# Moving the w_ada units two splits earlier, and reordering ScalarE and VectorE in the attention steps

### What does this kernel compute?

```python
def hybrid_layer(x, c_act, ...):
    mod = (c_act @ w_ada + b_ada)[:, None, :]                 # 1024 x 6144
    sh1, sc1, g1, sh2, sc2, g2 = jnp.split(mod, 6, axis=-1)
    h = rmsnorm(x, norm1_w) * (1 + sc1) + sh1
    u = h @ w_in                                              # 1024 x 5632
    u_pool, u_conv, b_conv, c_conv, q, k, v, gate_logits = jnp.split(u, offsets, axis=-1)
    y_pool = pool_mixer(u_pool, pool_w, pool_scale)
    y_conv = b_conv * causal_short_conv(c_conv * u_conv, conv_w)
    q = apply_partial_rope(rmsnorm(q), cos, sin); k = apply_partial_rope(rmsnorm(k), cos, sin)
    o = causal_attention(q, k, v)                             # 8 heads of 64
    gates = jax.nn.sigmoid(gate_logits)
    merged = gates[0] * (y_pool @ p_pool) + gates[1] * (y_conv @ p_conv) + gates[2] * (y_attn @ p_attn)
    x = x + g1 * (merged @ w_out)
    h2 = rmsnorm(x, norm2_w) * (1 + sc2) + sh2
    return x + g2 * ((jax.nn.silu(h2 @ w_gate) * (h2 @ w_up)) @ w_down)
```

### What was edited?

The second group of `w_ada` units (the fourth and fifth modulation vector) moves from behind splits 11 to 18 to behind splits 9 to 16, in the order of the loads and in VectorE's program. VectorE's units now come right behind their split; in the attention steps that is ahead of `take_o`, `soft_max` and `pool_windows` and not behind them. `take_mod(2)` moves from step 7 to step 9. On ScalarE, Exp of head i - 2 now comes ahead of the copy to `pt` of head i - 3.

```diff
--- before.py
+++ after.py
@@ -70,7 +70,7 @@
 ADA = 4
 AHEAD = 2 * ADA + 1
 GATE_AT = (4, 5, 6)
-NORM_AT = (11, 12, 13, 14, 15, 16, 17, 18)
+NORM_AT = (9, 10, 11, 12, 13, 14, 15, 16)
 FF_AT = tuple(S_FF + i for i in (2, 4, 6, 8, 10, 11, 12, 14, 16, 18, 20, 22))
 AFTER = {s: AHEAD + i for i, s in enumerate(GATE_AT + NORM_AT + FF_AT + (S_DOWN + 6,))}
 assert AHEAD % RAW == 0 and max(AFTER) == S_DOWN + 6 and len(AFTER) == 6 * ADA and max(FF_AT) < S_DOWN
@@ -942,11 +942,6 @@
                         act.wait_ge(*pct_done.at(l, 1))
                         for b, dst in enumerate((pp[:, :, PAD:PAD + T], zp[:, :, PAD:PAD + T], bg[:, :, :])):
                             act.activation(dst, chunks(mp[:, b, :]), ACT.Copy).then_inc(pct_taken.sem, 1)
-                    h = i - 3
-                    if 0 <= h < HEADS:
-
-                        act.wait_ge(*pt_done.at(l, h + 1))
-                        act.activation(pt[:, :], mp[:, 2, 0:3 * P], ACT.Copy).then_inc(pt_taken.sem, 1)
                     h = i - 2
                     if 0 <= h < HEADS:
 
@@ -954,6 +949,11 @@
                         for t, (a, b) in enumerate(((0, P), (P, 3 * P))):
                             act.activation(sc[:, h % 2, a:b], sc[:, h % 2, a:b], ACT.Exp, bias=nmax[:, h % 2, t:t + 1],
                                            accum_out=rsum[:, h % 2, t:t + 1]).then_inc(e_done.sem, 1)
+                    h = i - 3
+                    if 0 <= h < HEADS:
+
+                        act.wait_ge(*pt_done.at(l, h + 1))
+                        act.activation(pt[:, :], mp[:, 2, 0:3 * P], ACT.Copy).then_inc(pt_taken.sem, 1)
                     if i >= 10:
                         for g in range(2):
                             sigmoid(2 * (i - 10) + g)
@@ -1329,9 +1329,6 @@
                     dve.wait_ge(*hi_done.at(l, s + 1))
                     dve.tensor_tensor(slot(wlo, s % SPLIT, units, cols), slot(raw, g % RAW, units, cols),
                                       slot(whi, s % SPLIT, units, cols).bitcast(F32), ALU.subtract).then_inc(raw_read[g % RAW].sem, 1)
-
-                def unit(s):
-
                     if s in AFTER and l == LAYERS - 1 and AFTER[s] >= 6 * ADA:
                         g = G_OF["ada", AFTER[s]]
 
@@ -1622,7 +1619,6 @@
                 qkcur, poolcur = qkw[:, l, :, :], poolw[:, l, :, :]
                 for s in range(10):
                     split(s + 2)
-                    unit(s + 2)
                     if s % 2:
                         take_w_in(s // 2)
                     if l == 0 and s == 0:
@@ -1631,7 +1627,7 @@
                         rope()
                     if 5 <= s < 9:
                         qk_norm_rope(s - 5)
-                    if s == 7:
+                    if s == 9:
                         take_mod(2)
 
                 dve.wait_ge(*pair_free[0].at(l, 6))
@@ -1647,7 +1643,6 @@
                         pool_windows()
                     if i == 7:
                         short_conv()
-                    unit(10 + i + 2)
 
 
                 dve.wait_ge(*acc_read.at(l, 5))
```

### What does the profiler show before the change?

The page is one execution under the profiler, slowest core; times in us unless marked ns, Lnnn a source line. Parts: engine busy times, 40 slices in busy tenths (PEclk is TensorE's granted clock), DMA queues, the critical chain, the costliest instruction groups (busy, mean ns, idle before and its releaser), DMA issues.

```text
span 1736.0 us, 18871 instructions
## 1 busy us (share of the span) xinstructions
PE 1564.1 (90%) x7463; PEld 1075.1 (62%) x7463; DVE 937.9 (54%) x1410; ACT 622.2 (36%) x883; POOL 49.9 (3%) x66
## 2 busy tenths in 40 slices
PE   2899989999799998999979977999878996999995
PEld 2687867888678776888868764333327785433331
DVE  5888677865588876754377763110026767211102
ACT  2354644433345454444345631111114561111111
POOL 2000000000000000000030100000000200000000
PEclk9999999999899999999989898999999988999998
DMA  9677346976478633765474155999976407699994
GB/s 343 210 257 271 127 169 226 316 244 219 141 259 276 213 141 122 275 210 197 149 199 157 49 222 231 409 409 409 409 275 208 155 5 291 240 409 409 409 409 181
DMA packets 149964, 427.65 MB, mean 246 GB/s; under 512 B 8105, under 2 KB 16545, under 8 KB 149873
## 3 DMA queue, kind: packets, MB, share of 16 engines
q1 hardware_dynamic: 146192, 417.43, 65.6%
q0 software_dynamic: 3456, 8.87, 1.8%
q10 hardware_dynamic: 224, 0.07, 0.0%
HBM read 425.30 MB, written 1.05 MB: 246 GB/s over the span
## 4 chain that ended last, share of the span: by engine, by line
PE 58%; DVE 19%; DMA 8%; SPq 7%; ACT 4%; issue 3%; DVEq 0%; ACTq 0%
PE gp L2219 23%; PE gp L2622 9%; PE gp L2433 8%; SPq L735 7%; DVE wlo L1330 5%; PE gp L2641 4%; DMA raw<-in_w_in 4%; PE mp L2662 2%; DMA raw_more<-in_exp_w_up 2%; PE gp L2607 2%; ACT whi L843 2%; DMA raw_deep<-in_w_ada 1%; DVE acc L1240 1%; DVE ft L1384 1%; PE mp L2490 1%
## 5 line engine op out<-in xcount | busy, mean ns | idle before, releaser
L1330 DVE TENSOR_TENSOR wlo<-raw,whi 128x2048 fp32r<-128x2048 f32 (+1 forms) x132 | 289.2, 2194 | 174.9 <-ACT whi L843 173.2
L843 ACT ACTIVATE whi<-raw 128x2048 fp32r<-128x2048 f32 (+1 forms) x132 | 241.8, 1837 | 300.7 <-PE gp L2219 160.4
L2219 PE MATMUL gp<-whi,xt_hi 128*128 128x512 f32 (+1 forms) x800 | 315.9, 395 | 23.2 <-DVE xt_lo L1394 8.4
L2219 PE MATMUL gp<-wlo,xt_hi 128*128 128x512 f32 (+1 forms) x800 | 308.6, 386 | 0.0
L2219 PE MATMUL gp<-whi,xt_lo 128*128 128x512 f32 (+1 forms) x800 | 308.6, 386 | 0.0
L2219 PEld LDWEIGHTS gp<-whi,xt_hi 128*128 128x128 f32 x800 | 152.5, 191 | 64.8 <-issue 13.5
L2219 PEld LDWEIGHTS gp<-whi,xt_lo 128*128 128x128 f32 x800 | 152.7, 191 | 30.5
L2219 PEld LDWEIGHTS gp<-wlo,xt_hi 128*128 128x128 f32 x800 | 152.8, 191 | 28.9 <-issue 1.0
L2086 DVE TENSOR_SCALAR pr<-slots,key,dg 128x128 f32<-128x128 f32 x64 | 19.3, 345 | 260.6 <-PE gp L2652 260.6
L2433 PE MATMUL gp<-whi,xt_hi 128*128 128x512 f32 (+1 forms) x224 | 85.4, 381 | 5.7 <-DVE xt_lo L1787 3.1
L1240 DVE SCALAR_TENSOR_TENSOR acc<-raw,cact,acc 128x1024 f32<-128x1024 f32 x69 | 88.5, 1282 | 2.5 <-DMA raw<-in_w_ada 1.0
(11 more groups left out here) (402 smaller groups left out, 2350.8 us busy)
## 6 DMA issues: line engine op xcount, KB each, us to landing
raw<-in_w_in SPq DMA_DIRECT2D x60, 1024.0 KB, 5.6
raw<-in_w_ada SPq DMA_DIRECT2D x42, 1024.0 KB, 5.4
raw_deep<-in_exp_w_down SPq DMA_DIRECT2D x36, 1024.0 KB, 17.0
raw_deep<-in_exp_w_gate SPq DMA_DIRECT2D x30, 1024.0 KB, 14.7
raw_deep<-in_exp_w_up SPq DMA_DIRECT2D x30, 1024.0 KB, 16.9
raw<-in_w_gate SPq DMA_DIRECT2D x20, 1024.0 KB, 5.2
raw<-in_w_up SPq DMA_DIRECT2D x20, 1024.0 KB, 5.1
raw<-in_w_down SPq DMA_DIRECT2D x20, 1024.0 KB, 5.0
```

Source lines behind the costliest of these rows:

```text
L843: act.activation(slot(whi, s % SPLIT, units, cols), slot(raw, g % RAW, units, cols), ACT.Copy).then_inc(hi_done.sem, 1)
L1330: dve.tensor_tensor(slot(wlo, s % SPLIT, units, cols), slot(raw, g % RAW, units, cols), slot(whi, s % SPLIT, units, cols).bitcast(F32), AL ...
L2219: mm = pe.matmul(gp[:, q % 2, t, 0:wide], a[:, chunk, ts], w[:, unit, c0:c0 + wide], start=first and n == 0 and m == 0, stop=last and n == ...
```

### What were the times without the change?

| | us |
|---|---|
| median of 3 runs | 1737.84 (1736.83 to 1744.87) |
| span of the profiled execution | 1736.0 |
| PE busy in it | 1564.1 (90%) |
| DVE busy | 937.9 (54%) |
| ACT busy | 622.2 (36%) |
| chain that ended last: PE / DVE / DMA / ACT | 58% / 19% / 8% / 4% |

### What was expected?

The prediction took TensorE to set the pace in the w_in and attention stretch; 5.5 us for the third vector plus 4.7 us for the attention loop, in two layers 20 us, gave 1757 us, range 1743 to 1768.

### What happened to the run time?

Change in run time: +1.5%.

The kernel after took 1764.04 us (median of 4 runs, 1761.2 to 1767.15) against 1738.4 us before (1736.83 to 1744.87): ratio 1.0153, 95% interval 1.0134 to 1.0173, so 26 us slower.

A forecast was written before the change was run, and what follows sets the result against it.

The forecast's parts named there:

- TensorE sets the pace, and a wait put in front of it is not regained: w_in and attention stretch of both layers: TensorE busy 54.00 of 54 us, so added waits there are not regained.
- The late third vector: Third modulation vector, before the q/k turns: grow ends near 540.6 us, TensorE ready near 535.1, a 5.5 us wait per layer.
- The longer attention loop: ScalarE half, split, softmax, Exp: w_ada unit and pt copy enter the loop, 57.8 us for 53.1, about 4.7 per layer.
- The unit of the step of head 0: Attention loop: the 2.60 us w_ada unit was put fully in the loop only in heads 1 and 2.
- The missing unit behind the pool windows: Attention steps: a gain, 2.6 us less on the one step where TensorE waited before.
- The forecast sum of 20 us: Both layers: 5.5 us for the third vector plus 4.7 us for the attention loop, in two layers 20 us, so 1757 us.

### Why the prediction had direction and size right, and where its steps failed

**The main cause** of the 26 us is VectorE's order in the attention steps: the `w_ada` unit of 2.60 us ahead of the softmax. With it put back behind the softmax and everything else of the change kept, the kernel took 1.0052 times the kernel before and not 1.0153, so some 17 us came back. As the only edit to the kernel before, this order cost 1.07% (19 us). ScalarE's half, VectorE's split, softmax, Exp and the next ScalarE half form a loop with one turn per head. The turn of head 2 in layer 1 took 7.06 us before, 9.62 us with that edit alone and 10.10 us after the whole change; the last step is the size of the copy (0.47 us) that now also stands in the loop. The Trainium skill, in "TensorE: Matmul & The Clock Gate", section "Architectural detail: the array is 16× 32×32, not 1× 128×128", states that ScalarE and VectorE work their queues in strict order. The trace agrees: in the run with the third vector's addition back in step 7, TensorE started the last scores of head 0 at 562.33 us, and their softmax started at 572.85 us, behind a split and a unit that had nothing to do with it, although VectorE had been idle for 3.60 us ahead of that split.

**"TensorE sets the pace, and a wait put in front of it is not regained"** was half right. The stretches from the first matmul of `sum_mod(2)` to that of `sum_mod(3)` grew from 200.9 to 225.4 us in the two layers, and nothing came back later. But it led to adding waits up, as if each stood alone.

**The late third vector, put at 5.5 us per layer,** is the step that failed. The wait came as forecast, 5.8 us in each layer, at the place that was named. Yet with only that vector's addition moved back to step 7, the kernel's ratio to the kernel before fell only from 1.0153 to 1.0134, and the stretches got shorter by 2.9 us for both layers, not by 11. TensorE made the q/k turns 4 us sooner and then waited 4.3 and 6.5 us for the first Exp. Another pair of runs says the same. Both have the earlier units, with VectorE's unit behind the softmax. With the third vector late and the copy behind Exp, TensorE waited 5.8 us per layer for that vector and the ratio was 1.0052; with both as before, there was no such wait and it was 1.0047. The bound was VectorE's queue up to the first softmax, and the wait for the third vector was the first place where TensorE met it. The prediction walked VectorE's queue to the third vector, correctly; as far as its text shows, it did not follow that queue on to the first softmax.

**What was left out: the two units that now stand in steps 7 and 8.** The prediction gave their VectorE time only to the third vector's lateness. Moved alone, with everything else as before, the eight earlier units cost 0.47% (8 us). With the accumulation of the first two cut to 8 columns, which leaves part of a vector out, and the loads left alone, the ratio was 0.9981 and those 8 us were gone. So what costs is VectorE's time in steps 7 and 8, 3.7 us per layer (VectorE's busy time fell from 938.7 to 931.4 us), and not the 1 MB loads. The path is the ring of three slots, which VectorE's units free late. With the earlier units alone, the weight unit that is split ahead of the first softmax was issued 29.7 us after `sum_mod(2)`, where it had been 23.6 us, and split and softmax came 6.2 us later; with the two accumulations cut it was issued at 27.0 us.

**The longer attention loop, put at 4.7 us per layer,** had the right mechanism and a size somewhat too small. Unit and copy together are worth 13.3 us in the two stretches (222.5 us with both, 209.2 us with neither, both with the third vector in step 7), or 6.6 us per layer; the two ratios, 1.0134 and 1.0047, give 15 us. The 4.7 us were net of the gain from the unit missing behind the pool windows, which both of these kernels have; less the 1.2 us that TensorE waited there before, some 5.4 us (by the ratios 6.4 us) stand against 4.7. Two parts were missing. The unit of the step of head 0 was taken for harmless, but its turn of the loop took 8.91 us where it had been 6.27. And nothing was put down for the clock.

**The clock.** TensorE's granted clock was 0.50 (1.2 GHz) right behind the wait of 5.8 us in layer 1. It was 0.75 on average in the ten microseconds that began 3.1 us after the end of a wait of 2.4 us. Before, it was 1.00 (2.4 GHz) in these steps of layer 1; in layer 0 it was 0.69 for five microseconds (170 to 175 us), behind five in which TensorE was busy 2.71 us. Windows of the kernel after:

```profile
556.00:560.00 4.00, 4.00 (x18) 3.90 (x18) 3.96 (x4) 0.49 (x1) 0.00 (x0) 0.50 0.74 262
600.00:610.00 10.00, 10.00 (x39) 7.81 (x39) 9.59 (x18) 3.17 (x6) 0.00 (x0) 0.75 0.31 105
```

The sixteen turns behind the first wait took 3.65 us, where the same turns took 1.91 us in layer 0 before. In the two stretches TensorE's longer busy time for the same matmuls makes up 9.2 of the 24.5 us.

**The missing unit behind the pool windows** was counted as a gain, and the trace fits: before, TensorE waited 1.2 us there for Exp in each layer, and after the change it does not. No run has this part alone.

**The forecast sum of 20 us** came near 26 us partly by luck: the term for the third vector, which was nearly free, stood in for the units in steps 7 and 8 and the clock, which were not counted. (5.5 and 4.7 us in two layers on 1737.8 us give 1758 us, not the 1757 that it states; this changes nothing.)

One way of taking the change apart adds up: 8 us for the earlier units, 15 us more for unit and copy in the loop, 3 us more for the late third vector. The shares depend on that order, and the intervals of the single ratios are up to 16 us wide. On the kernel before, the unit ahead of the softmax alone costs 19 us, with units in five heads and not in three.

What stays open is the share of the copy of `pt` behind Exp. With the units in the loop it was worth 5.8 us of stretch (8 us by the ratio); with them behind the softmax, the copy and the late third vector together were worth 2.2 us of stretch (1 us by the ratio). It was not run on the kernel before by itself.

### What carries over to other kernels?

A wait that the profile shows on the busiest engine tells where that engine met a late chain, not what removing it gives: follow the late engine's own queue to the next meeting before pricing it. In a loop that passes through several engines once per step, work put between two of its links costs its full time once the slack is gone (2.60 us made a turn of 7.06 into one of 9.62 us), and the same work behind the last link can be nearly free. Idle time on TensorE is to be priced together with the slower clock behind it: here 9 us for 15 us of new idle time.

### What did the runs show of the hardware that was not expected?

The granted clock was lower behind short waits too. After an idle time of 2.36 us and small matmuls behind it, eleven 512-column matmuls in a row took 427 ns from start to start, and then 227 ns again. A wide window hides such dips: the one behind the wait of 5.8 us is 0.50 in a window of 4 us, and 0.92 in the window of 54 us that holds it. PE's timeline in the kernel after, the wait, and two matmuls on either side of the return:

```profile
596.86 0.43 PE L2298 MATMUL mp<-u,pt 128*128 128x64 f32 x2 [2.36 <-ACT pt L956]
...
603.96 0.63 PE L2212 MATMUL gp<-wlo,xt_hi 128*128 128x512 f32 x1
604.38 0.63 PE L2212 MATMUL gp<-whi,xt_lo 128*128 128x512 f32 x1
...
605.33 0.40 PE L2212 MATMUL gp<-whi,xt_lo 128*128 128x512 f32 x1
605.56 0.39 PE L2212 MATMUL gp<-whi,xt_hi 128*128 128x512 f32 x1
```
